# Key decay differences on VectorE, and exponentials and squares ahead of the panel's eviction

## The chip, the cores and the metric

One core of one Trainium2 chip runs the whole layer. The metric is the device time of one execution in microseconds (us), the median of the runs.

## The reference

One layer over 1024 latent and 256 context tokens of width 1024: a half-step FFN, attention beside a gated linear attention (GLA) in both directions, the merge of both, and a second half-step FFN. The change acts in the GLA's scores and in the norms of queries and keys:

```python
def step(s, inp):                       # one GLA chunk
    qi, ki, vi, gi = inp
    b = jnp.cumsum(gi, axis=2)          # decay, summed along the chunk
    o_inter = jnp.einsum('bhcd,bhde->bhce', qi * jnp.exp(b), s)
    diff = b[:, :, :, None, :] - b[:, :, None, :, :]
    decay = jnp.exp(jnp.where(lower, diff, -jnp.inf))
    A = jnp.einsum('bhid,bhjd,bhijd->bhij', qi, ki, decay)
    ...

def rms_norm(x, g):                     # also of each head of q and k
    y = xf * lax.rsqrt(jnp.mean(xf * xf, axis=-1, keepdims=True) + EPS)
```

## The kernel before

Every engine has a program of its own, and semaphores order them. The input projection is a loop of units (one panel of 128 output columns by up to 512 tokens), each of 24 matmuls in three products of high and low parts; TensorE works through them without a break, and ScalarE evicts each unit's PSUM bank. Everything else of the mixers is woven between half units, numbered h = 2u and 2u + 1: each engine calls the same helpers with h, and each helper does what is due in that slot. The score matrix of a GLA chunk is made by levels: item n (32 of them, slots 80 to 114) multiplies queries and keys, each scaled by the exponential of a decay difference to the middle of a block, and a mask picks what that level gives. Pool makes the differences, ScalarE their exponentials one slot ahead, VectorE the products, TensorE the scores, VectorE takes them. Earlier in the loop, four modulation vectors are summed up part by part (8 parts each) on VectorE into one row, which TensorE sums over the partitions, VectorE copies and TensorE turns; later come the norms of queries and keys, whose squares ScalarE makes.

Of the kernel before, what the change touches and what calls it, by code (L numbers as in the profile page):

```python
# [28 lines left out]
P = 128  # L29
# [71 lines left out]
def build(nc, x, c, ctx_in, c_ctx, w_mod, b_mod, g_norm, w_ffn_up, w_ffn_down, w_in, g_q, g_k,  # L101
# [318 lines left out]
    def part_slot(n):  # L420
        return 12 + 10 * (n // PARTS) + n % PARTS

    def parts_dve(dve, h):

        for n in range(PART_VECS * PARTS):
            if part_slot(n) == h:
                v, k = divmod(n, PARTS)
                dve.wait_ge(part_loaded[n % 3], PART_LOADED0 + 16 * (n // 3 + 1))
                part, s = mod_part[n % 3][:, :], silu_c[:, k, 0:1]
                if k == 0:  # L430
                    if v == 0:
                        dve.wait_ge(h_saved, 16)
                    else:
                        dve.wait_ge(sums_done, v)
                    nc.vector.tensor_scalar(acc_lat[:, :], part, s, None, ALU.mult).then_inc(lat_added, 1)
                else:
                    dve.wait_ge(lat_added, n)
                    nc.vector.scalar_tensor_tensor(acc_lat[:, :], part, s, acc_lat[:, :], ALU.mult, ALU.add)\
                        .then_inc(lat_added, 1)
        for v in range(PART_VECS):  # L440
            if part_slot(v * PARTS) + 10 == h:
                dve.wait_ge(sums_done, v + 1)
                nc.vector.tensor_copy(part_rows[0][:, :], ps[7][:, 0:P])
                nc.vector.tensor_copy(part_rows[1][:, :], ps[7][:, P:2 * P]).then_inc(row_copied, 1)
            if part_slot(v * PARTS) + 12 == h:
                c0 = 8 * (PART_BASE + v)
                dve.wait_ge(row_turned, ROW_TURNED0 + v + 1)
                nc.vector.tensor_tensor(modv[:, c0:c0 + 8, 0], ps[6][:, 0:KT], cols_a[:, A_BMOD + c0:A_BMOD + c0 + 8],
                                        ALU.add).then_inc(sums_evac, 1)
                dve.wait_ge(sums_evac, v + 1)  # L450
                if v == 0:
                    gate_coef(1, slice(0, 1))
                if v == 2:
                    scale_coef(2, slice(0, 1))
                if v == 3:
                    gate_coef(2, slice(0, 1))

    def parts_pe(pe, h):

        for v in range(PART_VECS):  # L460
            if part_slot(v * PARTS) + 9 == h:
                pe.wait_ge(lat_added, (v + 1) * PARTS)
                if v >= 1:
                    pe.wait_ge(row_copied, ROW_COPIED0 + v)
                else:
                    pe.wait_ge(win_evac, PAIR_UNITS)
                for half in range(2):
                    for j in range(4):
                        q = 4 * half + j
                        mm = pe.matmul(ps[7][32 * j:32 * j + 32, P * half:P * half + P], ones[:, 0:32],  # L470
                                       acc_lat[:, q * P:(q + 1) * P], start=True, stop=True)
                mm.then_inc(sums_done, 1)
            if part_slot(v * PARTS) + 11 == h:
                pe.wait_ge(row_copied, ROW_COPIED0 + v + 1)
                if v >= 1:
                    pe.wait_ge(sums_evac, v)
                for half in range(2):
                    mm = pe.matmul(ps[6][:, 4 * half:4 * half + 4], part_rows[half][:, :], cst[:, K_SEL:K_SEL + 4, 0],
                                   start=True, stop=True)
                mm.then_inc(row_turned, 1)  # L480
# [1562 lines left out]
    def win_act(act, panel0):  # L2043
        act.wait_ge(h_saved, 16)
        inner = 0

        def pieces(h):
            decay_act(act, h)
            state_act(act, h)
            intra_act(act, h)  # L2050
            qk_act(act, h)
            first_act(act, h)
        for u, (i, c) in enumerate(win_units):
            pieces(2 * u)
            _, m, chunks, kind, target = win[i]
            t0, w = chunks[c]
            if c < len(chunks) - 1:
                inner += 1
                act.wait_ge(win_done, inner)
            else:  # L2060
                act.wait_ge(panel_used, panel0 + i + 1)
            src = win_psum(u, m, w)
            if kind == NARROW:
                high, low = win_psum(u, 2 * m, w)[0:m, :], win_psum(u, 2 * m, w)[m:2 * m, :]
                nc.scalar.activation(low_x[0:m, t0:t0 + w], high, ACT.Copy)
                nc.scalar.activation(low_x[m:2 * m, t0:t0 + w], high, ACT.Copy).then_inc(low_high, 1)
                nc.scalar.activation(low_x[3 * m:4 * m, t0:t0 + w], low, ACT.Copy).then_inc(win_evac, 1)
            elif kind == KEPT:
                nc.scalar.activation(target(t0, w), src, ACT.Copy).then_inc(win_evac, 1)
            else:  # L2070
                n = staged_units.index(u)
                if n >= 2:
                    act.wait_ge(saved[n % 2], 16 * (n // 2))
                nc.scalar.activation(staged[:, n % 2, 0:w], src, ACT.Silu if kind == SILU else ACT.Copy)\  # L2074
                    .then_inc(win_evac, 1)
                act.wait_ge(win_evac, u + 1)
                act.dma_start(target(t0, w), staged[:, n % 2, 0:w]).then_inc(saved[n % 2], 16)
            pieces(2 * u + 1)
# [209 lines left out]
    def state_dve(dve, h):  # L2288
        if h - 2 in BATCH_SLOTS:
# [5 lines left out]
            for s in range(s0, s1):  # L2295
                dst, src = DIRECTION_SLOTS[d][s], DIRECTION_SLOTS[d][s - 1]
                ch = DIRECTION_CHUNKS[d][s]
                for par in range(2):
# [4 lines left out]
                    else:  # L2303
# [3 lines left out]
                            .then_inc(g_state, 1)  # L2307


    g_lq, g_eq, g_qk, g_sc, g_pred, g_oz, g_oc = (sem("g_lq"), sem("g_eq"), sem("g_qk"), sem("g_sc"), sem("g_pred"),  # L2310
                                                  sem("g_oz"), sem("g_oc"))
    g_qd, g_qde = sem("g_qd"), sem("g_qde")
# [72 lines left out]
                                   start=True, stop=True)  # L2385
            mm.then_inc(g_sc, 1)

    def intra_act(act, h):
        for n in range(N_ITEMS):
            if ITEM_SLOTS[n] == h + 1 and n % N_SCORES:  # L2390
                act.wait_ge(g_lq, 4 * decayed(n) + 4)
                for e in (eqs[n % 3], eks[n % 3]):
                    nc.scalar.activation(e[:, :], e[:, :], ACT.Exp, scale=1.0 / GATE_NORM).then_inc(g_eq, 1)
        if h in OUT_SLOTS:
            g = OUT_SLOTS.index(h)
            act.wait_ge(g_oz, g + 1)
            if g >= 1:
                act.wait_ge(o_ss, 2 * g)
            for par in range(2):
                nc.scalar.activation(squares_of(par), halves_of(OUT_PAIR[par]), ACT.Square).then_inc(o_sq, 1)  # L2400
# [21 lines left out]
    def intra_pool(pool):  # L2422
        pool.wait_ge(g_kk, 4)
        pool.wait_ge(g_kt, 9)
        for n in range(N_ITEMS):
            g, lv, t, tok = item(n)
            if lv == 0:
                continue
            if n >= 3:
                pool.wait_ge(g_sc, n - 2)  # L2430
            s = CHUNK >> lv

            def halves(a):
                v = a.rearrange("p (n r s) -> p n r s", r=2, s=s)
                return v[:, :, 0, :], v[:, :, 1, :]
            fl, fr = halves(cum[:, t, tok])
            bl, br = halves(cum[:, 2 + t, tok])
            ql, qr = halves(eqs[n % 3][:, :])
            kl_, kr_ = halves(eks[n % 3][:, :])
            fref = fl[:, :, s - 1:s].to_broadcast([P, 512 // (2 * s), s])  # L2440
            bref = br[:, :, 0:1].to_broadcast([P, 512 // (2 * s), s])
            nc.gpsimd.tensor_tensor(qr, fr, fref, ALU.subtract).then_inc(g_lq, 1)  # L2442
            nc.gpsimd.tensor_tensor(ql, bl, bref, ALU.subtract).then_inc(g_lq, 1)
            nc.gpsimd.tensor_tensor(kl_, fref, fl, ALU.subtract).then_inc(g_lq, 1)
            nc.gpsimd.tensor_tensor(kr_, bref, br, ALU.subtract).then_inc(g_lq, 1)

    def intra_dve(dve, h):
        for n in range(N_ITEMS):
            if ITEM_SLOTS[n] != h:
                continue  # L2450
# [129 lines left out]
    def rope_load(sp):  # L2580
        for c, (t0, w) in enumerate(LAT):
            sp.dma_start(rope_t[c][:, :, :], rope[:, :, t0:t0 + w].rearrange("a p t -> p a t")).then_inc(rope_loaded, 16)

    def qk_act(act, h):
        for x, (kind, t, c) in enumerate(QK_UNITS):
            if kind == "v":
# [1 line left out]
            m = normed_units.index(x)  # L2588
            t0, w = ALL[c]
            src, r = srcs[x % 4][:, 0:w], qk_r[m % 2][:, 0:w]  # L2590
            if h == QK_SLOTS[x]:
                src_ready(act, x)
                if m >= 2:
                    act.wait_ge(k_norm, m - 1)
                nc.scalar.activation(r, src, ACT.Square).then_inc(k_sq, 1)
            if h == QK_SLOTS[x] + 1:
                act.wait_ge(k_ss, m + 1)
                nc.scalar.activation(r, ps[SS_BANKS[m % 2]][:, 0:w], ACT.Ln, bias=eps, scale=1.0 / HD)\
# [790 lines left out]
```

## Time and profile before

| what | value |
|---|---|
| median of 3 runs | 2575.49 us (2574.96 to 2579.27) |
| the profiled execution | 2582.66 us, its span 2580.9 us |
| TensorE busy over the span | 2521.7 us (98%) |
| VectorE, ScalarE, Pool busy | 1720.6, 1011.7, 248.6 us |
| TensorE busy of 20 us, with granted clock: 1000 to 1020 us | 16.41, 0.91 |
| the same, 1220 to 1240 and 1240 to 1260 us | 16.36, 0.96 and 20.00, 0.96 |
| the same, 1360 to 1380 us | 16.87, 1.00 |
| VectorE busy from 1160 to 1340 us | 128.6 of 180 us |
| VectorE without a gap, behind the exponentials of one group's end | 1223.22 to 1236 us |
| Pool's differences, L2442 to L2445 (28 of each) | 24.9, 23.4, 20.8, 20.7 us |
| a 128x256 operation of VectorE in float32 (L2682) | 0.48 us |

The loop of the input projection runs from about 940 to 1460 us of the span, the 32 items from 1170 to 1333 us. TensorE decides the time; what the other engines do counts where TensorE waits for it. The granted clock is given as a share of full speed (1.00 is 2.4 GHz).

### The profile page before, as it was taken

To read this page: it belongs to the slowest core of one execution; us is meant where nothing else is said; L and a number is where in the kernel's file an instruction comes from. 1 tells how busy PE (TensorE), PEld (TensorE's weight loads), DVE (VectorE), ACT (ScalarE), POOL (GpSimd) and SP (SyncE) were. 2 spreads that over 40 slices of the span, in tenths; PEclk is the share of its full clock that TensorE was granted. 3 is DMA by queue.
4 is the path that set the end of the run, shared out by engine and by line. 5 is a ranking of instruction groups with operands and counts; after the bars stand their busy time and mean duration, and the time that the engine had idled before them with its cause. 6 is when DMAs were issued, how large, how long until landed. Compare 5 with 4: busy or idle time off the path is not lost.

```text
span 2580.9 us, 38702 instructions
## 1 busy us (share of the span) xinstructions
PE 2521.7 (98%) x14222; PEld 2111.2 (82%) x14222; DVE 1720.6 (67%) x2780; ACT 1011.7 (39%) x1744; POOL 248.6 (10%) x356
## 2 busy tenths in 40 slices
PE   6999999999999999999999999999999999999998
PEld 5999888888888877877777799988778888888887
DVE  4667766666666687377765589967467666666665
ACT  4446222222222353243345788851133222222234
POOL 0000000000000000004420066540000000000001
PEclk8999999999999999999999999999999999999999
DMA  9875212111211236312225300024301111111112
GB/s 335 255 224 174 82 49 63 51 49 49 61 53 57 63 136 212 128 54 69 82 92 158 107 5 2 18 86 139 118 17 56 51 57 49 49 49 49 55 59 90
DMA packets 243951, 229.08 MB, mean 89 GB/s; under 512 B 8525, under 2 KB 195706, under 8 KB 243066
## 3 DMA queue, kind: packets, MB, share of 16 engines
q1 hardware_dynamic: 235840, 213.51, 26.4%
q10 hardware_dynamic: 7994, 13.97, 1.4%
q8 instruction: 78, 1.28, 0.2%
q14 instruction: 39, 0.32, 0.0%
HBM read 200.97 MB, written 26.48 MB: 88 GB/s over the span
## 4 chain that ended last, share of the span: by engine, by line
PE 87%; DVE 4%; DMA 4%; ACT 2%; issue 2%; ACTq 0%; SPq 0%; POOL 0%; DVEq 0%; POOLq 0%
PE psum L243 13%; PE psum L245 12%; PE psum L244 12%; PE psum L1053 10%; PE psum L1056 10%; PE psum L1055 10%; PE psum L2800 3%; DMA raw<-in_w_ffn_up_dram 2%; PE psum L2820 1%; PE psum L2819 1%; PE psum L2769 1%; PE psum L2770 1%; PE psum L1469 1%; PE psum L1470 1%; PE psum L1471 1%
## 5 line engine op out<-in xcount | busy, mean ns | idle before, releaser
L243 PE MATMUL psum<-hidh,wh 128*128 128x512 f32 x704 | 275.9, 392 | 0.0
L245 PE MATMUL psum<-hidh,wl 128*128 128x512 f32 x704 | 274.1, 389 | 0.0
L244 PE MATMUL psum<-hidl,wh 128*128 128x512 f32 x704 | 274.0, 389 | 0.0
L1281 DVE SCALAR_TENSOR_TENSOR h<-psum,gates,h 128x512 f32<-128x512 f32 x304 | 219.3, 747 | 70.0 <-PE psum L245 69.4
L1229 DVE TENSOR_TENSOR wl<-raw,wh 128x512 fp32r<-128x512 f32 x210 | 144.2, 687 | 147.0 <-ACT wh L1126 147.0
L243 PE MATMUL psum<-nh,wh 128*128 128x512 f32 (+1 forms) x584 | 235.7, 404 | 0.0
L245 PE MATMUL psum<-nh,wl 128*128 128x512 f32 (+1 forms) x584 | 224.4, 384 | 0.0
L244 PE MATMUL psum<-nl,wh 128*128 128x512 f32 (+1 forms) x584 | 224.4, 384 | 0.0
L1126 ACT ACTIVATE wh<-raw 128x512 fp32r<-128x512 f32 x207 | 123.2, 625 | 192.7 <-PE psum L245 175.6
L243 PEld LDWEIGHTS psum<-hidh,wh 128*128 128x128 f32 x704 | 132.1, 188 | 29.4 <-issue 2.2
L245 PEld LDWEIGHTS psum<-hidh,wl 128*128 128x128 f32 x704 | 132.1, 188 | 27.7
L244 PEld LDWEIGHTS psum<-hidl,wh 128*128 128x128 f32 x704 | 132.2, 188 | 26.8
L2442 POOL TENSOR_TENSOR eq<-cum 128x256 f32<-128x256 f32 x28 | 24.9, 891 | 1235.1 <-DVE la L2183 1155.0
L1156 ACT ACTIVATE u_t<-psum 128x512 f32<-128x512 f32 x84 | 50.3, 599 | 236.7 <-PE psum L1056 236.7
L243 PEld LDWEIGHTS psum<-nh,wh 128*128 128x128 f32 x584 | 111.6, 191 | 26.9 <-issue 3.3
L245 PEld LDWEIGHTS psum<-nh,wl 128*128 128x128 f32 x584 | 111.3, 191 | 22.3
L244 PEld LDWEIGHTS psum<-nl,wh 128*128 128x128 f32 x584 | 111.5, 191 | 21.7 <-issue 2.6
L1126 ACT ACTIVATE wh<-s_t 128x512 fp32r<-128x512 f32 x41 | 26.0, 635 | 196.9 <-PE psum L245 184.8
L1229 DVE TENSOR_TENSOR ring5l<-raw,ring5h 128x512 fp32r<-128x512 f32 x63 | 43.5, 690 | 84.1 <-ACT ring5h L1126 84.0
L1156 ACT ACTIVATE p_t<-psum 128x512 f32<-128x512 f32 x84 | 50.3, 598 | 110.3 <-PE psum L1056 68.0
L2074 ACT ACTIVATE staged<-psum 128x512 f32<-128x512 f32 (+1 forms) x54 | 31.8, 589 | 153.7 <-PE psum L245 153.6
L1755 POOL TENSOR_TENSOR y_rows<-y_scaled,g_row 128x1024 f32<-128x1024 f32 x4 | 9.5, 2376 | 840.9 <-ACT y_scaled L1749 840.9
(523 smaller groups left out, 6852.1 us busy)
## 6 DMA issues: line engine op xcount, KB each, us to landing
raw<-in_w_ffn_up_dram SPq DMA_DIRECT2D x132, 512.0 KB, 3.9
raw<-in_w_ffn_down_dram SPq DMA_DIRECT2D x66, 512.0 KB, 4.3
mod_raw<-in_w_mod_dram SPq DMA_DIRECT2D x20, 1024.0 KB, 10.9
raw<-in_w_in_dram SPq DMA_DIRECT2D x34, 512.0 KB, 3.9
mod_part<-in_w_mod_dram SPq DMA_DIRECT2D x32, 512.0 KB, 4.6
gates_saved<-staged ACTq DMA_DIRECT2D x40, 256.0 KB, 2.0
merge_gate<-gates_saved SPq DMA_DIRECT2D x8, 1024.0 KB, 5.0
x_rows<-in_x_dram SPq DMA_DIRECT2D x8, 512.0 KB, 8.7
```

The lines of the kernel that those rows point to most:

```text
L243: pe.matmul(o, hi_w, hi_x, start=first, stop=False)
L244: pe.matmul(o, hi_w, lo_x, start=False, stop=False)
L245: return pe.matmul(o, lo_w, hi_x, start=False, stop=last)
L1053: pe.matmul(bank, ring_hi[s][:, cols], hi, start=FIRST[i] and k == 0, stop=False, skip_group_check=not FIRST[i])
L1055: pe.matmul(bank, ring_hi[s][:, cols], lo, start=False, stop=False, skip_group_check=not FIRST[i])
L1056: mm = pe.matmul(bank, ring_lo[s][:, cols], hi, start=False, stop=k == 3, skip_group_check=not FIRST[i])
L1126: nc.scalar.activation(ring_hi[self.ring(r)], self.source(r), ACT.Copy).then_inc(piece_hi, 1)
L1156: nc.scalar.activation(o, bank, ACT.Copy).then_inc(bank_copied, 1)
L1229: nc.vector.tensor_tensor(ring_lo[self.ring(r)], self.source(r), ring_hi[self.ring(r)].bitcast(F32), ALU.subtract)\
L1281: nc.vector.scalar_tensor_tensor(hk, ps[self.DOWN[i % 4]], gates[:, self.gate_i, k, 0:1], hk, ALU.mult, ALU.add).then_inc(self.down_free, 1)
L2074: nc.scalar.activation(staged[:, n % 2, 0:w], src, ACT.Silu if kind == SILU else ACT.Copy)\
L2800: mm = pe.transpose(turned_of(i, r)[:, (kt - a) * P:(kt - a + 1) * P], key_tile(i, kt), ident)
```

## The change

VectorE, no longer Pool, makes the differences of the keys, two slots ahead of the item (`key_decays`); Pool keeps those of the queries, and each side has a semaphore of its own. ScalarE's exponentials (`intra_decays`) and its squares for the norms (`qk_square`) are called through `ahead(h)`: for an even slot before the slot's other pieces, as before but ahead of them, for an odd slot also before the eviction of the unit. Of the four modulation vectors, the first one's sum over the partitions, its copies and its turn come two slots later (`part_end`); those of the other three stay.

```diff
@@ -420,6 +420,9 @@
     def part_slot(n):
         return 12 + 10 * (n // PARTS) + n % PARTS
 
+    def part_end(v):
+        return part_slot(v * PARTS) + (11 if v == 0 else 9)
+
     def parts_dve(dve, h):
 
         for n in range(PART_VECS * PARTS):
@@ -438,11 +441,11 @@
                     nc.vector.scalar_tensor_tensor(acc_lat[:, :], part, s, acc_lat[:, :], ALU.mult, ALU.add)\
                         .then_inc(lat_added, 1)
         for v in range(PART_VECS):
-            if part_slot(v * PARTS) + 10 == h:
+            if part_end(v) + 1 == h:
                 dve.wait_ge(sums_done, v + 1)
                 nc.vector.tensor_copy(part_rows[0][:, :], ps[7][:, 0:P])
                 nc.vector.tensor_copy(part_rows[1][:, :], ps[7][:, P:2 * P]).then_inc(row_copied, 1)
-            if part_slot(v * PARTS) + 12 == h:
+            if part_end(v) + 3 == h:
                 c0 = 8 * (PART_BASE + v)
                 dve.wait_ge(row_turned, ROW_TURNED0 + v + 1)
                 nc.vector.tensor_tensor(modv[:, c0:c0 + 8, 0], ps[6][:, 0:KT], cols_a[:, A_BMOD + c0:A_BMOD + c0 + 8],
@@ -458,7 +461,7 @@
     def parts_pe(pe, h):
 
         for v in range(PART_VECS):
-            if part_slot(v * PARTS) + 9 == h:
+            if part_end(v) == h:
                 pe.wait_ge(lat_added, (v + 1) * PARTS)
                 if v >= 1:
                     pe.wait_ge(row_copied, ROW_COPIED0 + v)
@@ -470,7 +473,7 @@
                         mm = pe.matmul(ps[7][32 * j:32 * j + 32, P * half:P * half + P], ones[:, 0:32],
                                        acc_lat[:, q * P:(q + 1) * P], start=True, stop=True)
                 mm.then_inc(sums_done, 1)
-            if part_slot(v * PARTS) + 11 == h:
+            if part_end(v) + 2 == h:
                 pe.wait_ge(row_copied, ROW_COPIED0 + v + 1)
                 if v >= 1:
                     pe.wait_ge(sums_evac, v)
@@ -2050,8 +2053,14 @@
             intra_act(act, h)
             qk_act(act, h)
             first_act(act, h)
+
+        def ahead(h):
+            intra_decays(act, h)
+            qk_square(act, h)
         for u, (i, c) in enumerate(win_units):
+            ahead(2 * u)
             pieces(2 * u)
+            ahead(2 * u + 1)
             _, m, chunks, kind, target = win[i]
             t0, w = chunks[c]
             if c < len(chunks) - 1:
@@ -2307,6 +2316,7 @@
                             .then_inc(g_state, 1)
 
 
+    g_lk, G_LK0 = silu_c_done, 5
     g_lq, g_eq, g_qk, g_sc, g_pred, g_oz, g_oc = (sem("g_lq"), sem("g_eq"), sem("g_qk"), sem("g_sc"), sem("g_pred"),
                                                   sem("g_oz"), sem("g_oc"))
     g_qd, g_qde = sem("g_qd"), sem("g_qde")
@@ -2385,12 +2395,15 @@
                                    start=True, stop=True)
             mm.then_inc(g_sc, 1)
 
-    def intra_act(act, h):
+    def intra_decays(act, h):
         for n in range(N_ITEMS):
             if ITEM_SLOTS[n] == h + 1 and n % N_SCORES:
-                act.wait_ge(g_lq, 4 * decayed(n) + 4)
+                act.wait_ge(g_lq, 2 * decayed(n) + 2)
+                act.wait_ge(g_lk, G_LK0 + 2 * decayed(n) + 2)
                 for e in (eqs[n % 3], eks[n % 3]):
                     nc.scalar.activation(e[:, :], e[:, :], ACT.Exp, scale=1.0 / GATE_NORM).then_inc(g_eq, 1)
+
+    def intra_act(act, h):
         if h in OUT_SLOTS:
             g = OUT_SLOTS.index(h)
             act.wait_ge(g_oz, g + 1)
@@ -2428,23 +2441,39 @@
                 continue
             if n >= 3:
                 pool.wait_ge(g_sc, n - 2)
-            s = CHUNK >> lv
-
-            def halves(a):
-                v = a.rearrange("p (n r s) -> p n r s", r=2, s=s)
-                return v[:, :, 0, :], v[:, :, 1, :]
-            fl, fr = halves(cum[:, t, tok])
-            bl, br = halves(cum[:, 2 + t, tok])
-            ql, qr = halves(eqs[n % 3][:, :])
-            kl_, kr_ = halves(eks[n % 3][:, :])
-            fref = fl[:, :, s - 1:s].to_broadcast([P, 512 // (2 * s), s])
-            bref = br[:, :, 0:1].to_broadcast([P, 512 // (2 * s), s])
+            fl, fr, fref, bl, br, bref = decay_halves(n)
+            ql, qr = item_halves(eqs[n % 3][:, :], lv)
             nc.gpsimd.tensor_tensor(qr, fr, fref, ALU.subtract).then_inc(g_lq, 1)
             nc.gpsimd.tensor_tensor(ql, bl, bref, ALU.subtract).then_inc(g_lq, 1)
-            nc.gpsimd.tensor_tensor(kl_, fref, fl, ALU.subtract).then_inc(g_lq, 1)
-            nc.gpsimd.tensor_tensor(kr_, bref, br, ALU.subtract).then_inc(g_lq, 1)
+
+    def item_halves(a, lv):
+        v = a.rearrange("p (n r s) -> p n r s", r=2, s=CHUNK >> lv)
+        return v[:, :, 0, :], v[:, :, 1, :]
+
+    def decay_halves(n):
+
+        g, lv, t, tok = item(n)
+        s = CHUNK >> lv
+        fl, fr = item_halves(cum[:, t, tok], lv)
+        bl, br = item_halves(cum[:, 2 + t, tok], lv)
+        fref = fl[:, :, s - 1:s].to_broadcast([P, 512 // (2 * s), s])
+        bref = br[:, :, 0:1].to_broadcast([P, 512 // (2 * s), s])
+        return fl, fr, fref, bl, br, bref
+
+    def key_decays(dve, h):
+        for n in range(N_ITEMS):
+            if ITEM_SLOTS[n] == h + 2 and n % N_SCORES:
+                if n >= 3:
+                    dve.wait_ge(g_sc, n - 2)
+                else:
+                    dve.wait_ge(g_kt, 9)
+                fl, fr, fref, bl, br, bref = decay_halves(n)
+                kl_, kr_ = item_halves(eks[n % 3][:, :], n % N_SCORES)
+                nc.vector.tensor_tensor(kl_, fref, fl, ALU.subtract).then_inc(g_lk, 1)
+                nc.vector.tensor_tensor(kr_, bref, br, ALU.subtract).then_inc(g_lk, 1)
 
     def intra_dve(dve, h):
+        key_decays(dve, h)
         for n in range(N_ITEMS):
             if ITEM_SLOTS[n] != h:
                 continue
@@ -2581,6 +2610,15 @@
         for c, (t0, w) in enumerate(LAT):
             sp.dma_start(rope_t[c][:, :, :], rope[:, :, t0:t0 + w].rearrange("a p t -> p a t")).then_inc(rope_loaded, 16)
 
+    def qk_square(act, h):
+        for x, (kind, t, c) in enumerate(QK_UNITS):
+            if kind != "v" and h == QK_SLOTS[x]:
+                m, w = normed_units.index(x), ALL[c][1]
+                src_ready(act, x)
+                if m >= 2:
+                    act.wait_ge(k_norm, m - 1)
+                nc.scalar.activation(qk_r[m % 2][:, 0:w], srcs[x % 4][:, 0:w], ACT.Square).then_inc(k_sq, 1)
+
     def qk_act(act, h):
         for x, (kind, t, c) in enumerate(QK_UNITS):
             if kind == "v":
@@ -2588,11 +2626,6 @@
             m = normed_units.index(x)
             t0, w = ALL[c]
             src, r = srcs[x % 4][:, 0:w], qk_r[m % 2][:, 0:w]
-            if h == QK_SLOTS[x]:
-                src_ready(act, x)
-                if m >= 2:
-                    act.wait_ge(k_norm, m - 1)
-                nc.scalar.activation(r, src, ACT.Square).then_inc(k_sq, 1)
             if h == QK_SLOTS[x] + 1:
                 act.wait_ge(k_ss, m + 1)
                 nc.scalar.activation(r, ps[SS_BANKS[m % 2]][:, 0:w], ACT.Ln, bias=eps, scale=1.0 / HD)\
```

## Rows read from the trace of the kernel before

**Rows 1.** Waits of TensorE, 1000 to 1420 us: total us, times, longest us.
```profile
PE psum L2384 <- DVE ek L2463: 6.7, 6, 3.4
...
PE psum L470 <- DVE acc_lat L438: 3.6, 1, 3.6
```

**Rows 2.** Waits of TensorE, 1340 to 1500 us.
```profile
PE psum L2638 <- ACT qk_r L2595: 4.7, 6, 1.7
```

**Rows 3.** Timeline of VectorE, 958 to 1014 us: start, us, line, operation [idle before].
```profile
988.35 0.74 DVE L435 TENSOR_SCALAR acc_lat<-mod_part,silu_c 128x1024 f32<-128x1024 f32 x1
...
991.93 0.69 DVE L202 CAST wh<-raw 128x1024 fp32r<-128x1024 f32 x1 [1.25 <-PE psum L245]
...
995.96 1.49 DVE L2183 TENSOR_TENSOR la<-dexp,gk_f 128x1280 f32<-128x1280 f32 x1 [1.68 <-ACT dexp L2160]
...
1011.28 1.28 DVE L438 SCALAR_TENSOR_TENSOR acc_lat<-mod_part,silu_c,acc_lat 128x1024 f32<-128x1024 f32 x1 [0.74 <-DMA mod_part<-in_w_mod_dram]
```

## The prediction

> TensorE bounds the kernel: it is busy 98% of the span, so only its idle time at a clock near full can be won. In the stretch where the change acts it waits 6.7 us for the decayed keys, 3.6 us for the second modulation sum's last addition [rows 1], and 4.7 us for the squares of the query and key norms [rows 2].
>
> Keys: the score matmuls wait because ScalarE takes the exponentials of every item in an odd half unit behind the panel's eviction, and once a group also behind the logarithm and its table loads; VectorE then starts late and runs 13 us without a gap. Ahead of the eviction the exponentials can run during the matmuls before. Pool gives up 41.5 us of work, VectorE takes 56 differences; at no more than 0.48 us (its nearest 128x256 row) that is under 27 us, on an engine 71% busy there. I expect 4.5 of the 6.7 us back, less 1.5 us because the first three items' differences stand ahead of the last states, for which TensorE waits already.
>
> Squares: ahead of evictions and copies, 3.5 of the 4.7 us come back. The clock's dips after these waits (0.96 over 40 us) should give some 1.5 us more.
>
> Sums: the first modulation sum moves two half units later, though TensorE did not wait for it. VectorE's next product [rows 3] must wait for it, about 4 us, of which its later idle time swallows most; the row copies land behind the key product, so TensorE stalls there instead, and the wait in rows 1 ends about 1.5 us later.
>
> Sum: -4.5 +1.5 -3.5 -1.5 +1.5 = -6.5 us.
>
> The other side: if VectorE's differences lengthen its unbroken run at each of the four group ends by 2 to 3 us and no wait goes, the time is about 2583 us.
>
> I predict 2569 us, range 2563 to 2577; faster by over 0.2%: 0.50, within: 0.38, slower: 0.12.

## The result, and the profile after

The kernel became slower: a median of 2588.61 us (2586.47 to 2592.02, 6 runs) against 2576.65 us (2574.96 to 2579.27, 6 runs), a ratio of 1.0047, 95% interval 1.0037 to 1.0057. That is 12.0 us more; the forecast was 2569 us, within 2563 to 2577. The profiled execution took 2592.02 us, its span was 2590.2 us.

The waits of TensorE from 930 to 1500 us of the kernel after (line, what it waited for: total us, times, longest us) answer to [rows 1] and [rows 2]; line numbers of the kernel after are up to 33 higher:

```profile
PE psum L2394 <- DVE ek L2492: 12.9, 10, 4.3
PE psum L481 <- DVE part_row L447: 4.5, 1, 4.5
PE psum L2366 <- DVE scores L2511: 2.4, 2, 2.0
...
PE psum L2394 <- DVE states L2314: 1.7, 1, 1.7
...
PE psum L2671 <- ACT qk_r L2620: 1.0, 1, 1.0
```

The wait for the squares fell from 4.7 to 1.0 us. The wait for the second sum went, and one of 4.5 us for the first sum's copied row came. The wait for the decayed keys did not fall, it rose from 6.7 to 12.9 us, and the scores are now awaited too (2.4 us).

VectorE's timeline around the first sum, 994 to 1003 us, answers to [rows 3]: the copies of the row (L446, L447) stand behind the key product L2192 and an addition, as forecast, and TensorE turns the row when they are done.

```profile
996.61 1.48 DVE L2192 TENSOR_TENSOR la<-dexp,gk_f 128x1280 f32<-128x1280 f32 x1
998.01 1.28 DVE L441 SCALAR_TENSOR_TENSOR acc_lat<-mod_part,silu_c,acc_lat 128x1024 f32<-128x1024 f32 x1
999.20 0.28 DVE L446 COPY part_row<-psum 128x128 f32<-128x128 f32 x1
999.40 0.28 DVE L447 COPY part_row<-psum 128x128 f32<-128x128 f32 x1
```

Stages say more than the span, because in the eight profiled executions of this study the projection began anywhere from 927.4 to 934.8 us, in stretches that no kernel changed. The view by line of the kernel after gives the first and last start of a group of matmuls (durations in ns, min/median/max, come first):

```profile
L2002 PE MATMUL psum<-nh,narrow x24: 276/388/470, 934.8 to 957.7; 128*64 128x512 f32 x16, 128*64 128x256 f32 x8
...
L2394 PE MATMUL psum<-eq,gk_f x64: 271/272/418, 1173.4 to 1313.2; 64*128 64x128 f32 x64
...
L2671 PE MATMUL psum<-qk_r,cst x22: 377/590/697, 1370.9 to 1468.5; 128*128 128x512 f32 x20, 128*128 128x256 f32 x2
...
L243 PE MATMUL psum<-nh,wh x584: 277/389/799, 960.9 to 1487.0; 128*128 128x512 f32 x174, 128*128 128x256 f32 x21
```

| stage, by these starts | before, us | after, us | difference |
|---|---|---|---|
| projection's first product to the first score | 932.2 to 1170.1: 237.9 | 934.8 to 1173.4: 238.6 | +0.7 |
| first score to the first norm's sum (items) | 1170.1 to 1354.8: 184.7 | 1173.4 to 1370.9: 197.5 | +12.8 |
| first norm's sum to the projection's last product | 1354.8 to 1476.3: 121.5 | 1370.9 to 1487.0: 116.1 | -5.4 |

Together +8.1 us; the profiled pair's spans differ by 9.3 us, and 2.6 us of that lie ahead of the projection. The loss is in the items. TensorE's busy time there (span, PE busy and count, PEld, DVE, ACT, Pool, granted clock, DMA share, GB/s), of before and then of after:

```profile
1170.10:1354.80 184.70, 177.27 (x1188) 137.18 (x1188) 127.03 (x174) 70.48 (x115) 80.31 (x104) 0.99 0.26 81
```

```profile
1173.40:1370.90 197.50, 181.23 (x1189) 139.68 (x1189) 150.10 (x227) 69.40 (x114) 45.09 (x52) 0.97 0.25 76
```

Of the 12.8 us, 8.8 us are idle time of TensorE (184.70 - 177.27 = 7.4, 197.50 - 181.23 = 16.3), and 4.0 us are the same matmuls (1188 and 1189 records) at a lower granted clock (0.97 for 0.99). VectorE is busy 150.1 of 197.5 us, 76%: not full.

Two places in the kernel after show how it comes about. In the timeline of all engines from 1249 to 1256 us (start, us, engine, line, operation), a score is done and only then two key differences run, and behind them the products of the next item:

```profile
1249.18 1.16 PE L2394 MATMUL psum<-eq,ek 64*128 64x128 f32 x16
...
1250.39 0.43 DVE L2472 TENSOR_TENSOR ek<-cum 128x256 f32<-128x256 f32 x1 [1.99 <-PE psum L2394]
1250.43 0.86 POOL L2446 TENSOR_TENSOR eq<-cum 128x256 f32<-128x256 f32 x1 [11.92 <-PE psum L2394]
...
1250.73 0.85 DVE L2473 TENSOR_TENSOR ek<-cum 128x256 f32<-128x256 f32 x1
...
1251.50 1.11 DVE L2490 SCALAR_TENSOR_TENSOR eq<-gq_f,eq 128x512 f32<-128x512 f32 x1
...
1252.53 0.68 DVE L2492 TENSOR_TENSOR ek<-gk_f,ek 128x512 f32<-128x512 f32 x1
...
1253.26 1.16 PE L2394 MATMUL psum<-eq,ek 64*128 64x128 f32 x16
```

VectorE sat idle for 1.99 us at the head of its slot, with the products' exponentials long made (ScalarE ended them at 1243.6), and then took 2.9 us from the score's end to the products' end; TensorE's half unit between them was just as long. No lead is left for the places where VectorE has more to do. VectorE's timeline from 1236 to 1244 us, at a group's end:

```profile
1236.29 0.73 DVE L2532 SCALAR_TENSOR_TENSOR gla_f<-gla_f,cols_b,gla_r 128x512 f32<-128x512 f32 x1
1237.05 0.99 DVE L2535 TENSOR_TENSOR gla_f<-gla_f,gz 128x512 f32<-128x512 f32 x1
1237.96 1.10 DVE L2532 SCALAR_TENSOR_TENSOR gla_f<-gla_f,cols_b,gla_r 128x512 f32<-128x512 f32 x1
1239.10 0.69 DVE L2535 TENSOR_TENSOR gla_f<-gla_f,gz 128x512 f32<-128x512 f32 x1
1239.70 0.69 DVE L202 CAST wh<-raw 128x1024 fp32r<-128x1024 f32 x1
1240.42 1.23 DVE L204 TENSOR_TENSOR wl<-raw,wh 128x1024 fp32r<-128x1024 f32 x1
1241.57 0.42 DVE L2472 TENSOR_TENSOR ek<-cum 128x256 f32<-128x256 f32 x1
1241.90 0.42 DVE L2473 TENSOR_TENSOR ek<-cum 128x256 f32<-128x256 f32 x1
1242.24 0.68 DVE L2490 SCALAR_TENSOR_TENSOR eq<-gq_f,eq 128x512 f32<-128x512 f32 x1
1242.84 0.69 DVE L2492 TENSOR_TENSOR ek<-gk_f,ek 128x512 f32<-128x512 f32 x1
```

and TensorE's from 1238 to 1249 us, where it waits 4.29 us for the last of these and then runs slowly:

```profile
1238.90 0.39 PE L245 MATMUL psum<-nh,wl 128*128 128x512 f32 x1
1243.58 1.30 PE L2394 MATMUL psum<-eq,ek 64*128 64x128 f32 x16 [4.29 <-DVE ek L2492]
1244.81 0.79 PE L243 MATMUL psum<-nh,wh 128*128 128x512 f32 x1
...
1246.25 0.63 PE L243 MATMUL psum<-nh,wh 128*128 128x512 f32 x1
1246.68 0.63 PE L244 MATMUL psum<-nl,wh 128*128 128x512 f32 x1
...
1247.93 0.39 PE L244 MATMUL psum<-nl,wh 128*128 128x512 f32 x1
1248.16 0.39 PE L245 MATMUL psum<-nh,wl 128*128 128x512 f32 x1
1248.39 0.40 PE L243 MATMUL psum<-nh,wh 128*128 128x512 f32 x1
```

### The profile page after: what moved, and what is told of

The parts are those of the page before. It is cut to its first block, busy times and chain, and to the rows that moved or that the text cites. A ratio compares the mean times of both kernels' runs of the same rounds, so it can differ in the third digit from the quotient of the medians.

```text
span 2590.2 us, 38730 instructions
## 1 busy us (share of the span) xinstructions
PE 2525.8 (98%) x14222; PEld 2115.8 (82%) x14222; DVE 1743.2 (67%) x2836; ACT 1009.4 (39%) x1744; POOL 210.2 (8%) x300
## 3 DMA queue, kind: packets, MB, share of 16 engines
q8 instruction: 78, 1.28, 0.2%
## 4 chain that ended last, share of the span: by engine, by line
PE 90%; DVE 5%; issue 1%; DMA 1%; ACT 1%; ACTq 0%; POOL 0%; SPq 0%; DVEq 0%; POOLq 0%
PE psum L243 13%; PE psum L245 13%; PE psum L244 13%; PE psum L1056 10%; PE psum L1058 10%; PE psum L1059 10%; PE psum L2833 3%; PE psum L1472 2%; PE psum L1473 2%; PE psum L1474 2%; PE psum L2853 1%; PE psum L2852 1%; PE psum L2802 1%; PE psum L2803 1%; PE psum L2394 1%
## 5 line engine op out<-in xcount | busy, mean ns | idle before, releaser
L1129 ACT ACTIVATE wh<-raw 128x512 fp32r<-128x512 f32 x207 | 123.1, 624 | 193.1 <-PE psum L245 175.6
L243 PEld LDWEIGHTS psum<-hidh,wh 128*128 128x128 f32 x704 | 132.1, 188 | 29.4 <-issue 2.2
L2833 PE MATMUL psum<-cst,prob 128*128 128x128 f32 x620 | 88.8, 274 | 0.6 <-DVE ptl L2972 0.5
```

The source lines that it names most:

```text
L243: pe.matmul(o, hi_w, hi_x, start=first, stop=False)
L1129: nc.scalar.activation(ring_hi[self.ring(r)], self.source(r), ACT.Copy).then_inc(piece_hi, 1)
L2833: mm = pe.transpose(turned_of(i, r)[:, (kt - a) * P:(kt - a + 1) * P], key_tile(i, kt), ident)
```

## Experiments

The theories: (1) the wait for the score at the head of VectorE's slot, in front of its products, holds the products back; (2) the differences' work on VectorE does, wherever it stands; (3) something else of the change does, the exponentials ahead of the eviction or the later sum. The kernel before took 2575.62 us (30 runs) beside the first four kernels and 2576.66 us (19 runs) beside the last two.

**The key differences behind the products.**

```diff
     def intra_dve(dve, h):
-        key_decays(dve, h)
         for n in range(N_ITEMS):
             if ITEM_SLOTS[n] != h:
...
+        key_decays(dve, h)
         for n in range(N_ITEMS):
             if TAKE_SLOTS[n] != h:
```

> As after the change, but VectorE makes the key differences behind its products of the slot, so their wait for the score of the item three before no longer stands ahead of those products; the work is the same. If the wait at the head of the slot is the cause, TensorE's wait for the decayed keys falls from 12.9 to 7 us or less and the time from 2588.6 to 2576-2581 us. If the work (32 us of differences on VectorE) is the cause, the wait stays at 11 us or more and the time at 2585-2589 us.

Measured: 2577.27 us, ratio 1.0005 (0.9995 to 1.0015); the items took 187.8 us (197.5 after, 184.7 before). Waits from 1160 to 1350 us:

```profile
DVE ek L2472 <- PE psum L2394: 9.8, 4, 5.0
...
PE psum L2394 <- DVE ek L2491: 8.9, 7, 3.7
...
PE psum L2366 <- DVE scores L2511: 1.2, 1, 1.2
```

With the same differences behind the products instead of ahead of them (29.4 us of work, 31.9 us after), 10.3 us of the 12.0 are gone (11.96 - 1.65 over the respective kernel before). The time is where theory 1 had it, the wait a little higher than its 7 us.

**The key differences back on Pool.**

```diff
+            kl_, kr_ = item_halves(eks[n % 3][:, :], lv)
...
+            nc.gpsimd.tensor_tensor(kl_, fref, fl, ALU.subtract).then_inc(g_lq, 1)
+            nc.gpsimd.tensor_tensor(kr_, bref, br, ALU.subtract).then_inc(g_lq, 1)
...
-        key_decays(dve, h)
```

> As after the change, but Pool makes the key differences again; exponentials and squares stay ahead of the eviction, the first modulation sum stays two slots later. If the move of the keys to VectorE is the cause, by its wait or by its work, TensorE's wait for the decayed keys falls to 5 us or less and the time to 2570-2577 us. If the exponentials ahead of the eviction, or the later sum, are the cause, the time stays over 2583 us.

Measured: 2573.0 us, ratio 0.9988 (0.9978 to 0.9997), so the move of the keys is the main cause, and theory 3 falls as one; the wait for the decayed keys ended a little above the 5 us expected. The items took 184.6 us, no less than before (184.7), though the exponentials stood ahead of the eviction. Waits from 1160 to 1350 us, with one line of the kernel before at the end:

```profile
DVE scores L2508 <- PE psum L2394: 15.4, 10, 3.2
...
PE psum L2394 <- DVE ek L2489: 5.4, 4, 3.2
...
DVE eq L2487 <- ACT ek L2403: 4.7, 1, 4.7
...
DVE eq L2461 <- ACT ek L2393: 18.1, 10, 5.6
```

VectorE's waits for ScalarE's exponentials fell from 18.1 us before to 4.7 us, but TensorE's wait only from 6.7 to 5.4 us, and its longest from 3.4 to 3.2 us: VectorE now waits for TensorE's scores instead. The one wait of 4.7 us that stayed stands right ahead of TensorE's longest. In the timeline of the run, the exponentials still come behind a logarithm and the table loads on either side of it (the second is shown), and VectorE then runs without a gap until TensorE may go on:

```profile
1215.64 1.28 ACT L2423 ACT_TABLE_LOAD   x1
...
1219.16 0.97 DVE L2487 SCALAR_TENSOR_TENSOR eq<-gq_f,eq 128x512 f32<-128x512 f32 x1 [4.66 <-ACT ek L2403]
...
1232.95 2.08 PE L2394 MATMUL psum<-eq,ek 64*128 64x128 f32 x16 [3.16 <-DVE ek L2489]
```

**The wait kept, the work away.** As the run above, with the wait at the head of the slot kept:

```diff
     def key_decays(dve, h):
...
                     dve.wait_ge(g_kt, 9)
-                fl, fr, fref, bl, br, bref = decay_halves(n)
-                kl_, kr_ = item_halves(eks[n % 3][:, :], n % N_SCORES)
-                nc.vector.tensor_tensor(kl_, fref, fl, ALU.subtract).then_inc(g_lk, 1)
-                nc.vector.tensor_tensor(kr_, bref, br, ALU.subtract).then_inc(g_lk, 1)
```

> As the run with the key differences back on Pool, but VectorE still waits at the head of each slot for the score of the item three before, without making anything there. If that wait alone is the cause, the time stands 6 us or more above the run without it, at 2580-2587 us; if the work is the cause, it stands within 2 us of that run.

Measured: 2575.29 us, ratio 0.9996 (0.9987 to 1.0006), 2.3 us above the run without the wait, with intervals that overlap; the items took 185.7 us. Five of its ten times lie from 2572.5 to 2573.8 us and five from 2576.8 to 2578.4 us, and the trace is of the lowest, so the cost of the wait alone is known only as 0 to some 4 us. Theory 1 as it was stated falls all the same, by a time well under its 2580 us: the wait alone costs little, although VectorE stood in it for 18.7 us, by the waits from 1160 to 1350 us (its waits for the scores that it takes fell from 28.1 to 10.4 us):

```profile
DVE eq L2488 <- PE psum L2394: 18.7, 9, 6.2
```

**The first sum not moved.**

```diff
-        return part_slot(v * PARTS) + (11 if v == 0 else 9)
+        return part_slot(v * PARTS) + 9
```

> As after the change, but the first modulation sum, its copies and its turn are two slots earlier again, as before. TensorE's 4.5 us wait for the copied row goes and the 3.6 us wait for the second sum's last addition comes back: 2586-2588 us, 1 to 2 us under the whole change, if the sum is a small part of the loss. If it is the main cause, under 2581 us.

Measured: 2583.58 us, ratio 1.0027 (1.0017 to 1.0037). Over its own kernel before it stands 8.0 us, the whole change 12.0 us, so the later sum costs some 4 us by the medians, more than expected, though the two intervals touch; it is not the main cause. The stage ahead of the items took 236.3 us in it, 238.6 us after. That stage varies as much among kernels that make the sum alike, though: over all traces it took 235.5, 236.3 and 237.9 us in the three with the sum as before, and 237.1 to 239.3 us in the five with it later, 1.5 us more by the means. TensorE's wait for the decayed keys stayed at 12.9 us, from 930 to 1500 us:

```profile
PE psum L2394 <- DVE ek L2492: 12.9, 10, 4.3
PE psum L473 <- DVE acc_lat L441: 3.4, 1, 3.4
```

**The key differences one slot ahead.** Same operations, same place at the head of the slot, without a wait of its own:

```diff
-            if ITEM_SLOTS[n] == h + 2 and n % N_SCORES:
+            if ITEM_SLOTS[n] == h + 1 and n % N_SCORES:
```

> As after the change, but VectorE makes the key differences one slot ahead of the item instead of two, still at the head of the slot and ahead of its products. The score of the item three before, which they need, was then already waited for in the slot before, so the same work stands at the same place without a wait of its own. If wait and work in one chain (score, differences, products, next score) are the cause, TensorE's wait for the decayed keys falls to 9 us or less and the time to 2575-2580 us. If the work ahead of the products is enough, the wait stays at 12 us or more and the time at 2584 us or more.

Measured: 2580.1 us, ratio 1.001 (1.0001 to 1.002); the items took 193.1 us. TensorE's waits, 930 to 1500 us:

```profile
PE psum L2394 <- DVE ek L2492: 11.3, 8, 4.1
```

It lies between the two expectations: the time at the upper end of the one for wait and work in a chain, the wait near the one for work alone. In the trace no difference waits for a score any more, and the differences took 28.8 us (31.9 us after). Work at the head costs even without a wait, and the wait in front of it adds to that. One thing more differs: ScalarE's exponentials are due in the same slot and waited 52.5 us for these differences (12.2 us after), which VectorE felt once, for 3.6 us.

**The squares alone.** The kernel before with the squares of the norms ahead:

```diff
+            qk_square(act, 2 * u)
             pieces(2 * u)
+            qk_square(act, 2 * u + 1)
```

> The kernel before with the squares of the norms ahead of the eviction, and nothing else of the change. If the squares are the whole of what the change gains, and the exponentials ahead bring nothing, TensorE's 4.7 us wait for the squares falls to 1 us and the time to 2569-2572 us, not above the run with the key differences back on Pool (2573.0 us). If the exponentials carried part of that run's gain, 2574 us or more.

Measured: 2571.97 us, ratio 0.9984 (0.9974 to 0.9993), 4.7 us under before; the last stage took 116.1 us, as in every kernel with the squares ahead, against 121.5 us. TensorE's wait for them, 930 to 1500 us:

```profile
PE psum L2644 <- ACT qk_r L2593: 0.9, 1, 0.9
```

It is not above the run with the keys on Pool, in which the exponentials stood ahead as well. That run also has the later sum, so the two times alone do not part a gain of the exponentials from the cost of the sum. The stage of the items, which the sum does not touch, took 185.2 us here, 184.6 us in that run and 184.7 us before: the exponentials ahead bring nothing there that shows.

## Why the prediction was wrong

**The main cause.** The change made the kernel 12.0 us slower because VectorE makes the key differences at the head of its slot, behind a wait for a score that TensorE has only just made and ahead of its own products for the next score. With the same differences behind the products the kernel took 2577.27 us, 1.65 us over the kernel before: 10.3 of the 12.0 us hang on that place. With the differences back on Pool and all else of the change kept it took 2573.0 us, 2.6 us under the kernel before.

**The step that failed** was the term for the keys: of TensorE's 6.7 us wait for the decayed keys 4.5 us were to come back, less 1.5 us, the latter for a longer wait for the last states. The wait for the decayed keys rose to 12.9 us, and the stage of the items (from the first score to the first norm's sum) took 197.5 us for 184.7 us; the wait for the last states rose by 0.7 us, from 1.0 to 1.7 us. The term failed in three ways.

First, the prediction priced the 56 differences as busy time on an engine busy 71% of that stretch and did not follow their place in its queue. The Trainium skill, "PSUM — Partial Sum Buffer", section "Engine vs sequencer instructions", calls VectorE's queue strictly first in, first out; the trace agrees, with 1.99 us in which VectorE stood at a difference although the products behind it had their exponentials. Before, the products of item n ran ahead of VectorE's wait for the score of item n - 1. After, the differences for item n + 2 need the buffer that the score of item n - 1 frees, so products came only behind score and differences: 2.9 us from one score's end to the products' end, while TensorE has 12 matmuls of 0.23 us, 2.8 us, between two scores. Where a group's last products (3.4 us) and a panel's split (1.9 us) came on top, TensorE waited 4.29 us (3.4 us before). VectorE was busy 76% of the stage.

Second, the prediction named two things ahead of ScalarE's exponentials, the panel's eviction and, once a group, a logarithm with its table loads; the change moves them ahead of the first only. With the keys on Pool and the exponentials ahead, VectorE's waits for exponentials fell from 18.1 to 4.7 us. The 4.7 us that stayed stand behind a logarithm and the two table loads around it (1.28 us each), and from there VectorE ran 13.7 us without a gap, for 13.3 us before, so TensorE's longest wait stayed at 3.2 us (3.4 before). TensorE's idle time in the stage fell by 1.3 us, but its matmuls took 1.2 us more, at a granted clock of 0.98 for 0.99, and the stage stayed at 184.6 us. So the exponentials ahead gave none of the 4.5 us.

Third, the size: the differences took 31.9 us (13.4 and 18.5 us for 28 each, 0.57 us on average), not under 27 us. 18 of the 56 took 0.83 us or more, and each of these overlapped one of Pool's differences, which the same scores release; those that overlapped none took 0.41 to 0.43 us.

How wait and work share the loss is settled only in part. Over the 184.7 us of the items before, the stage took 1.0 us more with the wait at the head kept and the differences on Pool (in the lowest of that kernel's ten times; by the medians that wait cost 2.3 us), 3.1 us with the work behind the products, 8.4 us with the work at the head but no wait of its own, and 12.8 us with both. The medians of the last two are 3.4 and 12.0 us over their kernels before. Neither alone reaches the whole loss; whether the place or the wait in front of it is the larger share stays open, since stages and medians divide it differently.

**The other side.** The prediction named a longer unbroken run of VectorE at the group ends, by 2 to 3 us at each of four, with about 2583 us, and gave slower a chance of 0.12. The mechanism was near, its price too low. At the end of the longest run TensorE's wait grew only from 3.4 to 4.3 us; the other 5.3 us by which the wait for the decayed keys grew are shorter waits elsewhere among the items, and the clock's share was left out.

**The clock.** The prediction expected 1.5 us back from the dips after the waits. In the stage of the items the granted clock fell from 0.99 to 0.97 instead, and the same 1188 or 1189 matmuls kept TensorE busy 181.2 us for 177.3 us: 4.0 of the 12.8 us. By an estimate from the granted clock of each us, the dip after the wait of 4.29 us cost 1.7 us, as much as the one after the 3.4 us wait before; what came on top is one dip of some 3.4 us after a wait of 1.98 us for the scores. In the stage of the norms, from the first norm's sum on, the granted clock was 1.00 before and after, so no clock came back there.

**Right: the squares.** Expected were 3.5 of 4.7 us. TensorE's wait for them fell to 1.0 us, and the stage of the norms from 121.5 to 116.1 us; with the squares moved alone the kernel took 2571.97 us, 4.7 us under before.

**Right in mechanism, its size not settled: the sum.** As forecast for the later modulation sum, the stall moved to the copied row (4.5 us) and the wait for the second sum (3.6 us before) went. Expected were 1.5 us; with the sum put back alone the kernel took 2583.58 us, 8.0 us over its kernel before instead of 12.0 us, so some 4 us by the medians, with intervals that touch. The stage ahead of the items took 1.5 us more, by the means of five traces with the later sum and three without, which spread over 2.2 and 2.4 us. So the size lies between what was forecast and some 4 us.

The stages add up to 8.1 us for 12.0 us by the medians, because the two profiled executions differ by 9.4 us only: the one of the kernel before took 2582.66 us, 6.0 us over its median, the one after 3.4 us over its own. Besides these stages, the one after began the projection 2.6 us later and took 1.4 us less behind it, in stretches that are the same in both; why is open.

## What to carry to other kernels

Before giving work to an engine with idle time, write down what stands behind it in that engine's queue and what its first wait releases: some 30 us of differences cost some 4 us behind the products and over 14 us ahead of them, both against the run with them on Pool. An operation for two slots ahead belongs behind the operations that the next slot needs, or it takes their lead even where it waits for nothing (193.1 us for the items, against 187.8 us behind the products). And a wait that the profile puts down to one engine (the exponentials) may hide the next one in the chain: when it was taken away, VectorE's idle time moved and the stage kept its length.

## What the runs showed of the hardware

After an idle gap of 4.29 us, TensorE's 128x512 matmuls followed one another at 0.43 us instead of 0.23 us from 1244.8 to 1247.9 us, at a granted clock of 0.50, its lower level (1.2 for 2.4 GHz); so by these starts the gap cost some 1.5 us more than itself. A gap of only 1.98 us at 1302.4 us was followed by a longer dip: from 1306 to 1312 us the granted clock was 0.50. Between the gap and the dip TensorE made the small matmuls of a group's output; the kernel before made the same ones without such a gap ahead of them, at a granted clock of 1.00. Two groups of four of them in the kernel after, the first at full clock and the second at the lower level:

```profile
1304.35 0.71 PE L2366 MATMUL psum<-scores,vlat 128*128 128x128 f32 x4 [1.98 <-DVE scores L2511]
...
1310.03 1.22 PE L2366 MATMUL psum<-scores,vlat 128*128 128x128 f32 x4
```

Of VectorE's 56 differences (128x256) in the kernel after, the 22 that overlapped none of Pool's took 0.41 to 0.43 us. 18 took 0.83 us or more, and each of these overlapped one of Pool's by 0.55 us or more. The other 16 overlapped one of Pool's too and took under 0.6 us: the one at 1250.39 us began 0.04 us ahead of Pool's and took 0.43 us, while Pool's took 0.86 us, for 0.62 us at its shortest, and VectorE's next one 0.85 us. The Trainium skill, "SBUF — State Buffer", section "Who interferes with whom", says that a VectorE instruction with two inputs in SBUF contends with a Pool instruction that reads SBUF; the trace agrees, 0.85 us for 0.42 us.
